# Order of the softmax steps on VectorE in the attention loops of a two-layer encoder

### Which function is being tuned?

```python
s = jnp.einsum('bhrnqd,bhrnkd->bhrnqk', qb, kw).astype(jnp.float32) * (hd ** -0.5)
s = s + bias[None, :, None, None]
s = jnp.where(valid[None, None, None], s, NEG_INF)
m = jnp.max(s, axis=-1, keepdims=True)
p = jnp.exp(s - m)
l = jnp.sum(p, axis=-1, keepdims=True)
o = jnp.einsum('bhrnqk,bhrnkd->bhrnqd', p, vw.astype(jnp.float32)) / l
...
# memory heads
s = jnp.einsum('bshd,bmhd->bhsm', q, kv[:, :, 0]).astype(jnp.float32) * (HEAD_DIM ** -0.5)
p = jax.nn.softmax(s, axis=-1)
o = jnp.einsum('bhsm,bmhd->bshd', p, kv[:, :, 1].astype(jnp.float32))
```

### What was edited?

In both loops DVE's two conditional blocks trade places: the scores and maxima of job j + 2 are now issued ahead of the normalisation of job j + 1. No instruction is added or dropped, and the programs of the other engines stay as they are.

```diff
@@ loop A
             for j in JOBS_A:
-                if j + 1 in JOBS_A:
-                    normalise(j + 1)
                 if j + 2 in JOBS_A:
                     scores(j + 2)
                     maxima(j + 2)
+                if j + 1 in JOBS_A:
+                    normalise(j + 1)
                 if j == 0:
                     lo(U_OUT_A + 2)
@@ loop B
             for j in JOBS_B:
-                if j + 1 in JOBS_B:
-                    normalise(j + 1)
                 if j + 2 in JOBS_B:
                     scores(j + 2)
                     maxima(j + 2)
+                if j + 1 in JOBS_B:
+                    normalise(j + 1)
                 if j == b0 + 2:
                     lo(U_MOE - 1)
```

### What does the profiler show before the change?

How to read it: one execution, slowest core, us unless ns; L and a number is a source line. 1 busy time by engine, 2 the same in 40 slices (tenths; PEclk the granted TensorE clock), 3 DMA queues, 4 the chain that set the end, 5 groups by cost and what they waited for, 6 DMA issues and landing times.

```text
span 1526.7 us, 18962 instructions
## 1 busy us (share of the span) xinstructions
PE 1480.0 (97%) x6888; PEld 1222.3 (80%) x6888; DVE 1192.3 (78%) x938; ACT 911.7 (60%) x730; POOL 8.7 (1%) x19
## 2 busy tenths in 40 slices
PE   8999889999999799999999999999999999999997
PEld 6888777888867688888888888888888888888885
DVE  5445656555486688899899889989889989988995
ACT  5443544443345567677576767766767757676772
POOL 0000010000000000000000000000000000000000
PEclk9999999999999799999999999999999999999999
DMA  9644325554544489899879989989989997998992
GB/s 372 249 181 178 138 90 189 175 190 177 193 172 170 167 313 364 319 363 377 326 302 376 386 302 378 375 310 370 380 320 360 375 375 306 381 381 304 379 371 83
DMA packets 62406, 439.58 MB, mean 288 GB/s; under 512 B 7024, under 2 KB 7152, under 8 KB 10016
## 3 DMA queue, kind: packets, MB, share of 16 engines
q1 hardware_dynamic: 60912, 434.20, 74.4%
q0 software_dynamic: 1456, 4.85, 0.9%
HBM read 437.98 MB, written 1.05 MB: 288 GB/s over the span
## 4 chain that ended last, share of the span: by engine, by line
PE 90%; DVE 6%; ACT 2%; issue 1%; DMA 0%; SPq 0%; ACTq 0%; DVEq 0%
PE PS L1203 27%; PE PS L1205 27%; PE PS L1204 27%; PE PS L1480 2%; PE PS L1523 2%; PE PS L1211 1%; DVE LOE L1072 1%; ACT HI L642 1%; DVE X L846 1%; DVE SM L833 1%; DVE LOD L752 1%; DVE X L850 1%; DMA RAW<-in_w 0%; ACT PR L476 0%; PE PS L1424 0%
## 5 line engine op out<-in xcount | busy, mean ns | idle before, releaser
L642 ACT ACTIVATE HI<-RAW 128x2048 fp32r<-128x2048 f32 x328 | 599.7, 1918 | 2.2 <-PE PS L1205 2.2
L1072 DVE TENSOR_TENSOR LOD<-RAW,HI 128x2048 fp32r<-128x2048 f32 x163 | 368.0, 2286 | 36.1 <-ACT HI L642 36.1
L1072 DVE TENSOR_TENSOR LOE<-RAW,HI 128x2048 fp32r<-128x2048 f32 x165 | 369.2, 2285 | 11.4 <-ACT HI L642 11.4
L1203 PE MATMUL PS<-HI,XEH 128*128 128x512 f32 x896 | 354.4, 396 | 0.4
L1205 PE MATMUL PS<-HI,XEL 128*128 128x512 f32 x896 | 349.6, 390 | 0.0
L752 DVE TENSOR_TENSOR LOD<-RAW,HI 128x2048 fp32r<-128x2048 f32 x71 | 162.5, 2291 | 159.9 <-ACT HI L451 159.9
L451 ACT ACTIVATE HI<-RAW 128x2048 fp32r<-128x2048 f32 x71 | 135.9, 1914 | 190.5 <-PE PS L1205 185.2
L672 ACT ACTIVATE EHTH<-PS 128x512 fp32r<-128x512 f32 x56 | 33.5, 598 | 276.1 <-PE PS L1523 276.1
L1203 PEld LDWEIGHTS PS<-HI,XEH 128*128 128x128 f32 x896 | 168.3, 188 | 36.5 <-DVE LOE L1072 3.3
L1205 PEld LDWEIGHTS PS<-HI,XEL 128*128 128x128 f32 x896 | 168.1, 188 | 36.0
L1204 PE MATMUL PS<-LOE,XEH 128*128 128x512 f32 x480 | 187.1, 390 | 0.0
(11 more groups left out here) (208 smaller groups left out, 1591.3 us busy)
## 6 DMA issues: line engine op xcount, KB each, us to landing
RAW<-in_we SPq DMA_DIRECT2D x334, 1024.0 KB, 7.1
RAW<-in_w SPq DMA_DIRECT2D x71, 1024.0 KB, 4.8
EARLY<-in_we SPq DMA_DIRECT2D x2, 1024.0 KB, 7.7
RAW<-in_w SPq DMA_DIRECT2D x3, 512.0 KB, 8.4
MTF<-in_memt SPq DMA_DIRECT2D x4, 256.0 KB, 7.1
XTF<-in_xt SPq DMA_DIRECT2D x1, 1024.0 KB, 13.9
X<-in_x SPq DMA_DIRECT2D x1, 1024.0 KB, 19.6
LNG<-in_a_ln_g POOLq DMA_DIRECT2D x2, 512.0 KB, 4.4
```

Source lines behind the costliest of these rows:

```text
L642: nc.scalar.activation(HI[:, split_slot(o)], RAW[:, s], ACT.Copy).then_inc(hi_done, 1)
L1072: nc.vector.tensor_tensor(lo_slot(split_slot(o)), RAW[:, s], HI[:, split_slot(o)].bitcast(f32), ALU.subtract).then_inc(lo_done, 1)
L1203: nc.tensor.matmul(out, xh, wh, start=first, stop=False)
```

### What were the times without the change?

| | |
|---|---|
| median of 3 runs | 1529.22 us (1528.53 to 1530.97) |
| profiled execution, its own time | 1528.87 us |
| its span | 1526.7 us |
| PE busy in the span | 1480.0 us (97%) |
| DVE busy in the span | 1192.3 us (78%) |
| ACT busy in the span | 911.7 us (60%) |

### Faster or slower?

New time over old: 1.0017, so close to no change.

| | before | after |
|---|---|---|
| median of 12 runs each, timed together | 1529.08 us (1527.10 to 1531.28) | 1530.87 us (1529.72 to 1534.50) |
| profiled execution, its own time | 1528.87 us | 1529.91 us |
| its span | 1526.7 us | 1527.7 us |

The ratio after to before is 1.0017, with a 95% interval of 1.0010 to 1.0025. That is 1.5 to 3.8 us, 2.6 us in the middle; the medians differ by 1.8 us. The change made the kernel slightly slower, by less than 0.2% as the middle value stands.

A forecast was written before the change was run, and what follows sets the result against it. PE was taken to bound the kernel, but in loop A to wait for DVE's normalisation. Loop A's 2.3 us and loop B's 0.2 us sum to 2.5 us: 1529.2 + 2.5 = 1531.7 us, range 1529.6 to 1534.0.

The forecast's parts named there:

- The main cause: Loop A: new ring of normalise, transposes, scores on PE, DVE's copy and maxima, normalise; PE replaces the exponential's idle time.
- The ring, step by step: Loop A, new order: job-2 step 6.6 us, those after it 4.8, 4.4, 3.9 and 3.9 us.
- The later start of the ring: Loop A: job 1's normalisation, behind job 2's scores and maxima, ends near 181.9 us instead of 180.9.
- forecast loss at job 6: End of loop A: job 6 ready at 205.6 us against 203.3 before, 2.3 us later.
- The ring before: Loop A, old order: DVE idles for the exponential once a turn, 1.26 us for a slot, 0.83 for a memory head.
- What the output projection adds: After loop A: the projection follows on PE, busy from there on, so job 6's 2.3 us delay reaches the end.
- Loop B: Projection units on PE hide DVE; only job 10 about 0.8 us late, mostly absorbed at the end, 0.2 us stays.
- The total: Whole kernel: 2.5 us slower, 1531.7 us; chance 0.63 within 0.2%, 0.33 slower by over 0.2%.
- The strongest way to the other side: Loop A: PE's scores run further ahead, removing at most 5.9 us, near 1525 us; chance 0.04 faster by over 0.2%.

### Why was the prediction right?

**The main cause.** In the first attention loop the new order on DVE puts PE into the ring, the closed chain of waits that sets the time of a turn. DVE now has to take the scores of the job two ahead before it normalises the job one ahead, and PE makes those scores only behind the transposes of the current job, which need its normalisation. The forecast named this mechanism, and the runs bear it out. DVE's waits for the exponential fell from 6.7 to 2.0 us, and its waits for PE's scores rose from 0.9 to 6.8 us. Job 6 reached PE 2.15 us later (29.96 against 27.81 us behind the same starting point). With the same DVE order but PE's scores made one job earlier, that went back to 27.75 us and the whole kernel to a ratio of 0.9997 (0.9988 to 1.0007); the same earlier scores under the old order moved nothing (27.79 us).

The normalisation really stands behind the scores ahead of it: with the new order job 1's exponential was done at 180.2 us, but its reciprocal started only at 181.16 us, once the maxima of job 2, ahead of it in program order, had ended. The Trainium skill, "TensorE: Matmul & The Clock Gate", section "Architectural detail: the array is 16× 32×32, not 1× 128×128", calls DVE's and ACT's queues strict FIFO. The trace agrees.

**The ring, step by step.** It was forecast at 6.6, 4.8, 4.4, 3.9 and 3.9 us for jobs 2 to 6, and took 6.60, 4.73, 4.39, 3.95 and 3.94 us. The durations given with the forecast add up to less, 6.5, 4.5, 4.3, 3.8 and 3.8 us, and it did not say what the other 0.6 us were. In the trace they are mainly hand-overs between the engines (0.04 and 0.06 us in job 5's step) and a copy with maxima that took 1.59 us in job 3's step where 1.5 was put. The later start of the ring was forecast at 1.0 us and was 0.94 us. The forecast loss at job 6 of 2.3 us was 2.15 us.

**The ring before.** It was said to wait for the exponential once a turn, 1.26 us for a slot and 0.83 us for a memory head. That was read too evenly: job 2's reciprocal did not wait at all, since 2.28 us of other DVE work (a low part of the weights) lay ahead of it, and those of jobs 1 and 4 waited 1.59 and 1.37 us. The forecast loss did not rest on it, as it compared the new chain's end with the end read from the trace before. But it hid that the new order also gains in one turn: job 3's step fell from 5.26 to 4.73 us.

**What the output projection adds.** It was forecast that job 6's delay passes to the projection whole. This missed a little: 0.24 us came back. In the old order DVE's copy of job 7's scores, which the projection has to wait for, ended only 0.11 us before the projection; in the new order it was done 2.11 us ahead. The loop's net loss is 1.91 us.

**Loop B.** Job 10 was forecast 0.8 us late with 0.2 us left at the end. It was 0.79 us late (11.65 against 10.86 us behind job 8's transposes) and 0.19 us was left, as PE's wait ahead of job 11's values fell from 1.29 to 0.69 us. With the new order in loop B alone the kernel took 1527.81 us, ratio 0.9992 (0.9983 to 1.0000), and with it in loop A alone 1531.93 us, ratio 1.0014 (1.0004 to 1.0024): the loss lies in the first loop.

**The total.** The forecast was 2.5 us, to 1531.7 us. The loops' terms as measured make 2.1 us; the timed runs say 2.6 us (1.5 to 3.8), with a median of 1530.87 us. That this is within 0.2% of before, which was held likelier than a larger loss, fits the middle value; the interval reaches past it.

**The strongest way to the other side.** It was said that if PE's scores ran further ahead only the exponential's idle time would be removed, 5.9 us at most. That bound was much too large. With PE's scores really made one job further ahead the first loop reached the projection only 0.29 us sooner than before: the transposes stay in the ring, since the buffer of the probabilities is reused only behind them, and the exponential, which ACT starts only behind its copy of the transposes, is waited for again (1.1 us in two of the turns).

**The clock.** It was no part of the forecast, and it is not the cause: among runs with the same mean granted clock of 0.992 the kernel took 1527.57 us before (median of 8) and 1529.91 us with the new order (median of 3). In the two profiled executions it hid most of the loss: the one before lost 1.65 us at half clock between the loops, the one after did not.

### What carries over to other kernels?

Before moving an instruction forward in an in-order queue, list what it waits for and whether that depends on the instruction it overtakes: here the overtaken normalisation was two steps upstream of the scores that were taken first, so one engine's idle time was traded for a longer one. If such an order is wanted, the producer has to run one job further ahead as well; both changes together broke even here, and neither paid. When a difference is of 2 us in 1530, compare positions inside the two traces from a common starting point, and runs of the same mean granted clock, since whole spans carry the clock's scatter.

### What did the runs show of the hardware?

In the router stage between 500 and 526 us PE's granted clock was at its half level for some 20 us in five of the six profiled executions and for 14 us in the one with the new order in loop B alone, and it fell again in the last microseconds of every one, where PE has no more work. Outside these, it fell to half for short stretches in four of the six, at different places: between the loops (240.9 to 244.3 us before; near 241 and 435 us with the new order and earlier scores), inside loop A (183 to 186 us with the new order in loop A alone, which also had one near 488 us, and 204 to 207 us with the old order and earlier scores). Ahead of these PE had waited 0.93 to 2.00 us, but the same waits in other executions brought no fall. Two such stretches could be priced, at 1.65 us (between the loops) and 1.24 us (inside loop A), not much less than the whole change. The Trainium skill, "TensorE: Matmul & The Clock Gate", section "Part 1: The HAM clock gate (the "warmup" mystery)", names 1.2 and 2.4 GHz as the two states of the clock gate and says that the number of slow matmuls at the start of one and the same kernel varies from run to run. The rows here agree with the two levels (starts 0.43 or 0.23 us apart for 512 columns); the scatter that they show lies in the middle of a kernel, in falls that differ between executions.
